# The last expert's rows joined by TensorE, with a matrix of ones, in place of a scatter

## What was changed

The last expert's 128 rows are no longer scattered. The block `experts` waits for 15 scatters only, and SyncE issues the reads of the eight tiles during the last expert, behind the 15th. A matrix `chosen` of 128 by 1024 holds a one where the last expert's row (its partition) belongs to that position: an iota loaded by DMA is compared with the expert's indices on VectorE. In `join_blocks`, TensorE multiplies `chosen` by the rows into two banks for each tile (`spread_out`), and VectorE adds the banks to the loaded tile. Along with it the order in the join is changed: `turn(t)` now stands directly before `gate(t)`; z leaves its bank by a plain copy (only banks 0 and 1 are used), and the eight Silu run at the end, on z in SBUF; the narrow product is made after the last gate product; a first Sqrt is issued at the block's start; the loads of `w_feat` are issued behind the stores of x.

```diff
...
     wg, wu, wd = k.expert_w
+    iota_in, index = c.sem("iota_in"), c.sem("last_index")
+    k.y_last = y[(NE - 1) % 2]
 
...
                 sp.dma_start(wd[e % 3][:, :, :], d["w_down"][e]).then_inc(k.wd_in[e % 3], 16)
+                if e == NE - 3:
+                    sp.wait_ge(s["x_turned"], NE - 3)
+                    sp.dma_start(k.chosen[:, :], d["iota"]).then_inc(iota_in, 16)
             sp.wait_ge(s["hidden"], NE - 1)
             sp.dma_start(k.w_z[:, :, :], d["w_z"]).then_inc(k.w_z_in, 16)
+            sp.wait_ge(s["y_added"], 16 * (NE - 1))
+            for t in range(NT):
+                sp.dma_start(k.x2[:, t, :], k.y_dram[P * t:P * t + P, :]).then_inc(k.tile_in[t], 16)
 
...
                     gather(e + 4)
+                if e == NE - 1:
+                    break
                 pool.wait_ge(s["y_made"], 2 * (e + 1))
...
                                              in_=y[e % 2][:, :], in_offset=None, compute_op=ALU.add).then_inc(s["y_added"], 16)
-            pool.wait_ge(s["y_added"], 16 * NE)
+            pool.wait_ge(s["y_added"], 16 * (NE - 1))
 
...
                     nc.vector.scalar_tensor_tensor(y[e % 2][:, at], c.bank(5 + half), k.valT[:, e:e + 1], k.gate_f[:, at],
-                                                   ALU.mult, ALU.mult).then_inc(s["y_made"], 1)
+                                                   ALU.mult, ALU.mult).then_inc(s["y_made"] if e < NE - 1 else k.last_made, 1)
+                if e == NE - 2:
+                    nc.vector.tensor_copy(k.last_index[:, :], k.idxT[:, NE - 1:NE]).then_inc(index, 1)
+                    dve.wait_ge(index, 1)
+                    dve.wait_ge(iota_in, 16)
+                    nc.vector.tensor_scalar(k.chosen[:, :], k.chosen[:, :], k.last_index[:, 0:1], None, ALU.is_equal).then_inc(k.last_made, 1)
 
...
                                      "normed", "turned", "by_act", "by_dve"))
+    warmed = c.sem("join_warmed")
+    spread, gathered, z_raw = c.sem("last_spread"), c.sem("last_added"), c.sem("z_raw")
     x_out, mix_in = [c.sem(f"x2_out{i}") for i in range(NT)], c.sem("norm_mix_in")
...
         def _(sp):
-            for t in range(NT):
-                sp.dma_start(x[:, t, :], k.y_dram[P * t:P * t + P, :]).then_inc(k.tile_in[t], 16)
             sp.dma_start(k.norm_mix[:, :], d["norm_mix"]).then_inc(mix_in, 16)
...
             sp.dma_start(w_ba[:, :, :], d["w_ba"]).then_inc(k.second_in, 16)
-            for i in range(2):
-                sp.dma_start(ring[i][:, :, :], d["w_feat"][i]).then_inc(ring_in[i], 16)
             for t in range(NT):
...
                 sp.dma_start(k.x_dram[P * t:P * t + P, :], x[:, t, :]).then_inc(x_out[t], 16)
+            for i in range(2):
+                sp.dma_start(ring[i][:, :, :], d["w_feat"][i]).then_inc(ring_in[i], 16)
             sp.wait_ge(turned, NT)
...
 
+        def spread_at(t):
+            at = (2, 0, 6, 2)[min(t, 3)] * BANK
+            return c.ps[:, at:at + D]
+
         def turned_at(t, q):
...
                 act.wait_ge(squared, t + 1)
+                if t == 0:
+                    act.wait_ge(warmed, 1)
                 nc.scalar.activation(stat[:, 1, t:t + 1], stat[:, 0, t:t + 1], ACT.Sqrt, bias=k.eps[:, 0:1]).then_inc(rooted, 1)
...
 
-            for t in range(NT + 3):
+            def raw_out(t):
+                act.wait_ge(product, t + 1)
+                nc.scalar.activation(z[:, t], c.bank(t % 2).rearrange("p (h n) -> p h n", h=GH), ACT.Identity).then_inc(z_raw, 1)
+
+            nc.scalar.activation(stat[:, 1, 0:1], k.eps[:, 0:1], ACT.Sqrt).then_inc(warmed, 1)
+            for t in range(NT + 2):
+                if 1 <= t < NT + 1:
+                    roots2(t - 1)
                 if t < NT:
-                    act.wait_ge(k.tile_in[t], 16 * 3)
+                    act.wait_ge(gathered, t + 1)
                     if t:
...
                     nc.scalar.activation(junk[:, 1, :], xw[:, t, :], ACT.Square, scale=D ** -0.5, accum_out=stat[:, 3, t:t + 1]).then_inc(weighed_sq, 1)
-                if 1 <= t < NT + 1:
-                    roots2(t - 1)
+                if t >= 2:
+                    if t == 2:
+                        act.wait_ge(mix_in, 16)
+                    turned_out(t - 2)
                 if t >= 3:
-                    if t == 3:
-                        act.wait_ge(mix_in, 16)
-                    turned_out(t - 3)
+                    raw_out(t - 3)
+            for t in range(NT - 1, NT):
+                raw_out(t)
+                act.wait_ge(ba_made, 1)
+                nc.scalar.activation(ba_rows[:, :, :], c.ps[:, 4 * BANK:6 * BANK].rearrange("p (b n) -> p b n", b=2), ACT.Identity).then_inc(ba_out, 1)
+                act.wait_ge(ba_picked, 1)
+                nc.scalar.activation(k.ba[:, :, :], c.bank(6)[:, 0:8 * NT].rearrange("p (t n) -> p t n", t=NT), ACT.Identity)
             for t in range(NT):
-                act.wait_ge(product, t + 1)
-                nc.scalar.activation(z[:, t], c.bank(t % 4).rearrange("p (h n) -> p h n", h=GH), ACT.Silu).then_inc(copied, 1)
-                if t == 5:
-                    act.wait_ge(ba_made, 1)
-                    nc.scalar.activation(ba_rows[:, :, :], c.ps[:, 4 * BANK:6 * BANK].rearrange("p (b n) -> p b n", b=2), ACT.Identity).then_inc(ba_out, 1)
-                if t == 6:
-                    act.wait_ge(ba_picked, 1)
-                    nc.scalar.activation(k.ba[:, :, :], c.bank(6)[:, 0:8 * NT].rearrange("p (t n) -> p t n", t=NT), ACT.Identity)
+                act.wait_ge(z_raw, t + 1)
+                nc.scalar.activation(z[:, t], z[:, t], ACT.Silu).then_inc(copied, 1)
 
...
                 dve.wait_ge(k.tile_in[t], 16 * 3)
+                dve.wait_ge(spread, t + 1)
+                nc.vector.tensor_tensor(x[:, t, :], x[:, t, :], spread_at(t), ALU.add).then_inc(gathered, 1)
+
+            def weigh(t):
+                dve.wait_ge(gathered, t + 1)
                 nc.vector.tensor_tensor(xw[:, t, :], x[:, t, :], k.norm_rows[:, :], ALU.mult).then_inc(weighed, 1)
...
             dve.wait_ge(k.norm_rows_in, 16)
-            for t in range(NT + 3):
+            for t in range(NT + 2):
                 if t < NT:
...
                     second(t - 1)
+                if 1 <= t < NT + 1:
+                    third(t - 1)
+                if t < NT:
+                    weigh(t)
                 if 2 <= t < NT + 2:
-                    third(t - 2)
-                if t >= 3:
-                    turned_out(t - 3)
+                    turned_out(t - 2)
             dve.wait_ge(by_act, NT)
...
                 pe.wait_ge(normed, t + 1)
+                if t == 1:
+                    pe.wait_ge(gathered, 3)
                 if t >= 2:
...
                 pe.wait_ge(by_dve, t + 1)
-                if t >= 4:
-                    pe.wait_ge(copied, t - 3)
+                pe.wait_ge(gathered, 2)
+                if t >= 2:
+                    pe.wait_ge(z_raw, t - 1)
                 for q in range(KD):
-                    last = nc.tensor.matmul(c.bank(t % 4), hT[:, q, P * t:P * t + P], w_z[:, q, :], start=q == 0, stop=q == KD - 1)
+                    last = nc.tensor.matmul(c.bank(t % 2), hT[:, q, P * t:P * t + P], w_z[:, q, :], start=q == 0, stop=q == KD - 1)
                 last.then_inc(product, 1)
 
-            turn(0)
-            turn(1)
+            def spread_out(t):
+                if t == 0:
+                    pe.wait_ge(k.last_made, 3)
+                if t >= 3:
+                    pe.wait_ge(gathered, t if t > 3 else 1)
+                for half in range(2):
+                    last = nc.tensor.matmul(spread_at(t)[:, BANK * half:BANK * half + BANK], k.chosen[:, P * t:P * t + P], k.y_last[:, BANK * half:BANK * half + BANK],
+                                            start=True, stop=True)
+                last.then_inc(spread, 1)
+
+            for t in range(4):
+                spread_out(t)
             for t in range(NT):
+                turn(t)
+                if 1 <= t and t + 3 < NT:
+                    spread_out(t + 3)
                 gate(t)
-                if t < 3:
-                    turn(2 * t + 2)
-                    turn(2 * t + 3)
-                if t == 5:
+                if t == NT - 1:
                     pe.wait_ge(by_act, NT)
...
                     last.then_inc(ba_made, 1)
-                if t == 6:
+                if t == NT - 1:
                     pe.wait_ge(ba_out, 1)
...
     k.norm_rows = k.tmp
+    k.chosen, k.last_index = c.area("chosen", F + 17408, SEQ), c.area("last_index", F + 37920, 1)
+    k.last_made = c.kept_sem("last_made")
+    k.x2 = c.area("x2", c.words - NT * D, NT, D)
     k.w_z, k.w_z_in = c.area("w_z", F + 5680, KD, 512), c.kept_sem("w_z_in")
...
     T, T3 = c.area("feat_rows", M + 32832, 3, 4, BANK), c.area("feat_rows3", M + 16384, 4, BANK)
-    join_blocks(c, k, d, loads, c.area("x2", top, NT, D), c.area("x2_weighed", top - NT * D, NT, D),
```

(2 more changed lines are left out.)

## The computation

```python
def ec_moe(h, w_router, w_gate, w_up, w_down):
    n = h.shape[1]
    cap = CAP_FACTOR * n // N_EXPERTS          # 128 rows for each of 16 experts
    aff = jax.nn.softmax(jnp.einsum('bnd,de->bne', h, w_router, ...), axis=-1)
    vals, idx = lax.top_k(jnp.swapaxes(aff, 1, 2), cap)
    def per_sample(hs, idx_s, val_s):
        xs = hs[idx_s]
        a = jnp.einsum('ecd,edf->ecf', xs, w_gate)
        u = jnp.einsum('ecd,edf->ecf', xs, w_up)
        y = jnp.einsum('ecf,efd->ecd', jax.nn.silu(a) * u, w_down) * val_s[..., None]
        return jnp.zeros_like(hs).at[idx_s.reshape(-1)].add(y.reshape(-1, hs.shape[-1]))
...
        x = x + g_f * ec_moe(h2, ...)
    return rmsnorm(x, norm_final)              # end of the first block
...
        h = rmsnorm_2(x, norm_mix_w[l])        # start of the second
        proj = h @ w_in[l]
        qa, ka, va, za, ba, aa, qb, kb, vb, ga, gb = jnp.split(proj, IN_SPLITS, axis=-1)
...
        oa = (rmsnorm_2(oa, gdn_norm_w[l]) * jax.nn.silu(za)).astype(x.dtype)
```

## Where the time went without the edit

| | before |
|---|---|
| median of 3 runs | 3254.76 us (3252.05 to 3257.2) |
| the profiled execution: its own time, its span | 3251.59 us, 3249.8 us |
| PE (TensorE) busy, share of the span | 3073.3 us, 95% |
| DVE (VectorE) busy | 1488.4 us, 46% |
| ACT (ScalarE) busy | 814.7 us, 25% |
| POOL (GpSimd) busy | 784.9 us, 24% |
| DMA, mean over the span | 103 GB/s |

### Its profile

One profiled execution on the slowest core, in us unless ns is written; L12 is line 12 of the kernel. 1 busy time (PEld: TensorE's weight loads), 2 busy tenths in 40 slices (PEclk: granted clock), 3 DMA queues, 4 the chain that ended last, 5 costly groups with the idle time before them and its releaser, 6 DMA issues. The chain is left out here.

```text
span 3249.8 us, 37123 instructions
## 1 busy us (share of the span) xinstructions
PE 3073.3 (95%) x14650; PEld 1746.2 (54%) x14650; DVE 1488.4 (46%) x2479; ACT 814.7 (25%) x1656; POOL 784.9 (24%) x635
## 2 busy tenths in 40 slices
PE   7999999999949999799999998899998999999999
PEld 4447756665424444344456656544445666665444
DVE  2216537664361111434322365412757877776234
ACT  3126524443121111312212116311111222222001
POOL 0004400000000110013113115321606655561323
PEclk9999999999979999899999999999999999999999
DMA  7210000002366888511000130011221221116543
GB/s 293 78 52 29 2 10 18 1 1 112 136 254 236 329 333 295 160 65 39 26 27 28 53 131 6 20 52 48 101 78 46 78 78 72 62 62 250 188 132 136
DMA packets 72316, 334.58 MB, mean 103 GB/s; under 512 B 10960, under 2 KB 12496, under 8 KB 58320
## 3 DMA queue, kind: packets, MB, share of 16 engines
q1 hardware_dynamic: 67536, 315.42, 25.5%
q0 software_dynamic: 4608, 16.78, 2.1%
HBM read 283.92 MB, written 48.23 MB: 102 GB/s over the span
## 5 line engine op out<-in xcount | busy, mean ns | idle before, releaser
L3222 PE MATMUL banks<-down_ring,down_sums 128*128 128x512 f32 x440 | 189.4, 593 | 2.8 <-DVE down_ring L3249 2.8
L822 PE MATMUL banks<-kT_b,qT_b 96*128 96x512 f32 (+1 forms) x384 | 158.7, 523 | 3.5 <-ACT prob_b L884 2.4
L2924 PE MATMUL banks<-hT,ffn_raw 128*128 128x512 f32 x352 | 156.5, 598 | 2.4 <-PEq L2426 1.3
L330 PE MATMUL banks<-w_in,hT 128*128 128x512 f32 (+1 forms) x384 | 157.5, 567 | 1.2 <-PEq L157 1.2
L728 POOL TENSOR_TENSOR prob<-prob,softmax_columns 128x640 f32<-128x640 f32 (+1 forms) x64 | 75.4, 1199 | 314.7 <-DVE softmax_columns L686 314.7
L3040 DVE SCALAR_TENSOR_TENSOR ffn_acc<-ffn_u,s_ffn_taps,ffn_acc 128x1023 f32<-128x1023 f32 x88 | 135.1, 1546 | 30.4 <-ACT ffn_acc L2977 28.8
L1281 POOL DMA_INDIRECT expert_x<-xn_rows,idxT x16 | 15.7, 983 | 529.7 <-POOLq L1018 522.6
L3222 PEld LDWEIGHTS banks<-down_ring,down_sums 128*128 128x128 f32 x440 | 83.7, 190 | 108.2 <-issue 102.7
L1662 PE MATMUL banks<-hT,side_ring 128*128 128x512 f32 x256 | 127.6, 618 | 1.3 <-PEq L2214 1.3
L1317 PE MATMUL banks<-expert_wg,expert_xT 128*128 128x512 f32 x256 | 114.8, 602 | 2.4 <-ACT expert_xT L1354 1.7
L330 PEld LDWEIGHTS banks<-w_in,hT 128*128 128x128 f32 x384 | 72.0, 190 | 81.7 <-issue 78.3
(11 more groups left out here) (580 smaller groups left out, 6119.2 us busy)
## 6 DMA issues: line engine op xcount, KB each, us to landing
down_ring<-in_w_down SPq DMA_DIRECT2D x132, 256.0 KB, 2.8
expert_wg<-in_w_gate SPq DMA_DIRECT2D x16, 2048.0 KB, 15.2
expert_wu<-in_w_up SPq DMA_DIRECT2D x16, 2048.0 KB, 20.7
expert_wd<-in_w_down SPq DMA_DIRECT2D x16, 2048.0 KB, 8.5
ffn_raw<-in_w_ffn SPq DMA_DIRECT2D x22, 1024.0 KB, 6.1
wmod_slab<-in_w_mod SPq DMA_DIRECT2D x6, 2048.0 KB, 8.0
act_rows<-ffn_acc SPq DMA_DIRECT2D x22, 512.0 KB, 2.7
act_rows<-act_rows SPq DMA_DIRECT2D x22, 512.0 KB, 8.6
```

Of the source, the lines that this page charges most:

```text
L330: last = nc.tensor.matmul(c.ps[:, base + a:base + b], h[:, q, :], k.w_in[i][:, q, 0:b - a], start=q == 0, stop=q == KD - 1)
L822: last = nc.tensor.matmul(scores(u)[:, a:b], heads[u // 2].q[u % 2], heads[u // 2].keys[u % 2][:, a:b], start=True, stop=True, skip_group_ ...
L2924: last = nc.tensor.matmul(c.bank(fi), wt[:, q, :], x[:, q, :], start=q == 0 and m != 2, stop=q == 3, skip_group_check=True)
L3222: return nc.tensor.matmul(c.bank(4 * (p % 2) + t), stationary_of(s)[:, P * t:P * t + P], w[s % RING][:, 0, :], start=j == 0, stop=j == N - 1)
```

## Forecast, written ahead of the run

The prediction took the kernel there to be a serial seam, then a TensorE-bound stretch. Its terms, -1.5 + 11 + 12 less up to 8, gave +14 us: 3268 us, range 3258 to 3277.

## Measured

Change in run time: +0.53%.

The changed kernel takes 3273.14 us (median of 6 runs, 3266.61 to 3275.06) against 3255.27 us before (median of 6, 3252.05 to 3257.2). The ratio is 1.0053, with a 95% interval from 1.0041 to 1.0065: slower by 17.9 us, where 13 us were forecast.

What follows compares the result with a forecast made beforehand.

Steps and rivals of the forecast that it cites:

- The tail: Behind the last gate product: narrow product, copy, pick, table load, eight Silu, product and store, about 16 us instead of 4.0.
- The start of the join: From the last scatter to the first gate product: that product starts near 1352.8 instead of 1354.27, 1.5 us won.
- The barrier put at 1333.5: Behind the experts: tile reads wait for the scatter landing about 1329, eight issues take 3.82 us, barrier near 1333.5.
- The added work on TensorE: Behind the first gate product: four spreads (7 us), one turn (1 us), three bubbles of about 1.2 us; some 11 us.
- The sum: Whole change: -1.5 + 11 + 12, less up to 8, gives +14 us.
- a clock that returns early: TensorE's clock after idling: an early return, with better overlap at the end, takes up to 8 us off.
- a tail that overlaps better: End of the join: more overlap than thought, together with an early clock return, takes up to 8 us off.

## Afterwards

### Why the prediction was right

The forecast was 3268 us, slower, in a range from 3258 to 3277; measured were 3273.14 us, 17.9 us more than before. The main cause of the slowdown is the work that the change put behind the last gate product: the stretch from there to the next stage's first product grew from 3.96 to 17.61 us, 13.65 of the 19.36 us by which the profiled seam grew (from VectorE's last expert product to the next stage's first product). With the Silu moved ahead, the last two turns one place forward and the narrow product put back before the last gate product, and the spreads and the rest of the change kept, that stretch was 3.98 us again and the kernel took 1.0005 times the time before (0.9996 to 1.0015) in place of 1.0053. The seam was then still 5.5 us longer than before, so the time somewhat flatters that repair. The later loads of w_feat and the Sqrt at the start were not tried alone; both were kept in that run, so they don't hold the tail.

**The tail.** The forecast said about 16 us in place of 4.0, from the narrow product, its copies and pick, a table load, eight Silu, a product and a store. It came to 17.6 us. The chain is the one forecast. Its last part was sized too small: eight products and eight stores of 256 KB come due at once. The last store was issued at 1441.29 and landed 3.1 us later, against 2.0 us for the last one before, and the next stage began 5.1 us after the last Silu (1439.90 to 1445.01), where it had been 3.3 us (1422.13 to 1425.45).

**The start of the join.** The forecast had the first gate product at 1352.8 in place of 1354.27, a gain of 1.5 us; it started at 1352.59. The reason given held too: the reads and the barrier came early, but the first tile waited for a spread at the low clock and VectorE had one more operation of 1.2 us for each tile. That it came within 0.2 us is partly luck. The barrier put at 1333.5, one spread at half the clock (3.6), the addition (1.2) and the 12.7 us from the first norm to the first gate product, as before, make 1351.0, and the forecast doesn't say what fills the rest up to 1352.8; the barrier came 1.2 us later than it was put, at 1334.7. In the kernel before, with the last scatter left out and the tiles read early but without spreads, the seam became 7.7 us shorter. So the removed wait was worth that much, and the spreads took most of it back: leaving them out in the changed kernel made the seam 7.15 us shorter, 5.65 us of it ahead of the first gate product.

**The added work on TensorE.** The forecast put four spreads, one more turn and three bubbles (gaps in which TensorE waits until a turned tile is copied out) at about 11 us. The pieces are near the forecast: from one turn to the next it is 9.46 us with a spread in between (1390.05 to 1399.51), and 9.24 us with a bubble of 1.26 us instead (1399.51 to 1408.75). But the stretch of the gate products grew by only 7.6 us. The step that failed here is that the sum counted the narrow product and its pick, 3.6 and 1.7 us, as new at the end and didn't take them away from the place where they had stood.

**The sum.** -1.5 + 11 + 12 gives 21.5 us, and the forecast took 7.5 of its "up to 8" us off for a clock that returns early and a tail that overlaps better. Neither paid: the clock came back in the middle of the spreads, too late for the first of them, and none of the tail's chain ran beside TensorE's gate products. What should have been taken off is the 5.3 us of moved work. The terms themselves were about 3 us too small: the tail was put at 12 us and measured 13.65, and the added work was put at 11 us where 7.6 and 5.3 make 12.9, 0.9 us of it from a first gate product that ran slower than the one before (9.08 against 8.19 us to the next turn). The three stretches of the profiles add up to +19.4 us. So the mechanism was right, and how near the forecast of +13 us came to the measured 17.9 is in part luck, since a deduction of 7.5 us for a wrong reason stands in for one of 5.3.

The granted clock in the changed kernel, from its windows (PE, PEld, DVE, ACT and POOL busy time, then the clock, DMA share and GB/s):

```profile
1333.00:1338.00 5.00, 3.26 (x4) 1.51 (x5) 0.17 (x2) 1.49 (x2) 0.00 (x0) 0.50 0.97 372
1338.00:1344.00 6.00, 6.00 (x13) 2.39 (x11) 4.90 (x8) 3.19 (x7) 0.00 (x0) 0.85 1.07 335
1344.00:1352.00 8.00, 1.47 (x9) 0.85 (x8) 7.57 (x14) 5.39 (x14) 0.00 (x0) 0.88 0.42 152
1352.00:1357.00 5.00, 4.41 (x6) 1.90 (x7) 3.45 (x7) 3.20 (x8) 0.00 (x0) 0.51 0.26 105
```

The spreads started on an idle TensorE at 0.50, the lower of its two levels (1.2 of 2.4 GHz); the level rose while they ran (0.85 on average over 1338 to 1344), and had fallen again when the first gate product started (0.51), behind a wait of 6.86 us. That product took 9.24 us against 7.03 us for one at the full level.

**The order that led to the tail.** With the eight Silu at the end ScalarE leaves the function table of the square roots only once, for one load of 1.28 us. The kernel before left it only once too (1.28 us at 1382.96), beside a gate product, so the order at the end saved no load. The Trainium skill (ScalarE: Activation LUTs, Rules for kernel authors) says to group functions by table set and do all of one set before switching, and under What ACT_TABLE_LOAD costs it gives about 1.28 us for the load and 1.38 us for a drain beside it. The trace agrees on the load (1.28 us at 1434.33) and shows no time for a drain: the load starts where the copy before it ends, and the first Silu follows it by 0.02 us. A faster order leaves the table only once too: with the Silu of the first seven tiles moved into the time of the last gate product and the eighth directly behind it, there is still one table load (1.28 us), the copy of the narrow product behind the Silu needs none, and the tail is 10.47 us. So putting the Silu in one group wasn't what cost the time; the place of the group was.

### What to carry to other kernels

When a stretch is bound by one engine and ends in a barrier, look at what stands behind that engine's last operation: an operation that was hidden costs its whole length once it is moved there. Taking a wait away at the front (7.7 us here) is worth only what is left after the price of what replaces it (7.15 us here, for TensorE products that start on an idle engine at a granted clock of 0.50), since the replacement stands on the same chain. A moved operation belongs into the sum twice, once with a minus sign.

### What the runs showed that was not expected

With only the Silu moved ahead, the tail behind the last gate product shrank to 10.47 us and not to 7: VectorE's four subtractions of 2.3 us for the next stage run before it weighs z, and they can start only when the last tile is turned out. With the last two turns one place forward and the narrow product back ahead of the last gate product, they began at 1410.75, 9 us before that gate product, and the tail was 3.98 us. An engine with much idle time still sets the end by its order.

The barrier behind the experts came at 1334.7 in the changed kernel, although VectorE's last product had ended at 1330.50: the eight issues on SyncE's queue took until 1333.01 (4.12 us), and the engines started 1.7 us later. All five profiled kernels that read the tiles early show the same: the barrier lies 1.66 to 1.69 us behind the end of the eight issues, but anywhere from 4.3 to 5.6 us behind the start of VectorE's last product. So the end of the issuing sets the barrier in these traces; moving the issues off that queue was not tried.
